# A hand-scheduled hybrid attention and state-space block on eight cores: another order of weight units and small steps, another weight layout, an eighth ring slot, constants made on chip, smaller last transfers

**Profiler page.** How to read it: one execution, slowest core, us unless ns; L and a number is a source line. 1 busy time by engine, 2 the same in 40 slices (tenths; PEclk the granted TensorE clock), 3 DMA queues, 4 the chain that set the end, 5 groups by cost and what they waited for, 6 DMA issues and landing times.

```text
span 350.3 us, 4323 instructions; the slowest of 8 cores (341.4 to 350.3 us)
## 1 busy us (share of the span) xinstructions
PE 311.9 (89%) x1714; PEld 171.2 (49%) x1714; DVE 180.0 (51%) x381; ACT 113.3 (32%) x181; POOL 9.2 (3%) x22
## 2 busy tenths in 40 slices
PE   0897899799999699999998879899997989999774
PEld 0682473274773277766435545332663663343442
DVE  3822878878803443089848950456998421310001
ACT  3721922868236814210610220540030730000021
POOL 0020000000000100001010000000000200000000
PEclk9999899999999989999999989959999999999998
DMA  7999999999999999895999866999989999999992
GB/s 204 320 324 332 329 342 324 322 332 327 341 319 307 322 328 342 286 309 190 309 316 346 287 230 250 325 298 342 302 318 301 327 340 334 344 338 341 345 369 97
DMA packets 17876, 108.23 MB, mean 309 GB/s; under 512 B 2368, under 2 KB 4032, under 8 KB 5696
## 3 DMA queue, kind: packets, MB, share of 16 engines
q1 hardware_dynamic: 17040, 107.16, 92.5%
q0 software_dynamic: 672, 0.58, 0.6%
q10 hardware_dynamic: 144, 0.21, 0.2%
HBM read 107.42 MB, written 0.52 MB: 308 GB/s over the span
## 4 chain that ended last, share of the span: by engine, by line
PE 52%; DMA 32%; DVE 8%; SPq 3%; issue 2%; ACT 1%; ACTq 0%
DMA ring<-in_w_units 24%; PE bank L654 23%; DMA early_slot<-in_w_units 8%; PE window L682 5%; PE window L684 5%; PE window L683 5%; DVE score_in L1212 3%; DVE top L1211 3%; PE scratch L766 3%; PE scratch L617 1%; PE bank L696 1%; SPq L566 1%; PE window L798 1%; PE window L811 1%; PE bank L711 1%
## 5 line engine op out<-in xcount | busy, mean ns | idle before, releaser
L654 PE MATMUL bank<-ring,x_own_fm 128*64 128x512 f32 (+1 forms) x464 | 104.2, 593 | 11.0 <-DMA ring<-in_w_units 11.0
L654 PEld LDWEIGHTS bank<-ring,x_own_fm 128*64 128x64 f32 x464 | 32.4, 142 | 69.8 <-issue 55.3
L682 PE MATMUL window<-w_hi,x_hi 128*128 128x512 f32 x128 | 51.9, 405 | 10.1 <-DVE x_lo L1182 10.1
L683 PE MATMUL window<-ring_lo,x_hi 128*128 128x512 f32 x128 | 51.0, 399 | 0.0
L684 PE MATMUL window<-w_hi,x_lo 128*128 128x512 f32 x128 | 50.9, 397 | 0.0
L682 PEld LDWEIGHTS window<-w_hi,x_hi 128*128 128x128 f32 x128 | 24.8, 194 | 20.0 <-issue 13.3
L1130 DVE TENSOR_TENSOR ring_lo<-ring,w_hi 128x2048 fp32r<-128x2048 f32 x7 | 16.0, 2291 | 34.2 <-ACT w_hi L894 34.2
L684 PEld LDWEIGHTS window<-w_hi,x_lo 128*128 128x128 f32 x128 | 24.7, 193 | 5.4
L683 PEld LDWEIGHTS window<-ring_lo,x_hi 128*128 128x128 f32 x128 | 24.8, 194 | 5.0
L894 ACT ACTIVATE w_hi<-ring 128x2048 fp32r<-128x2048 f32 (+1 forms) x8 | 14.4, 1803 | 29.0 <-DMA ring<-in_w_units 15.1
L1520 DVE TENSOR_TENSOR res<-bank,g_row 128x256 f32<-128x256 f32 (+1 forms) x3 | 1.5, 513 | 30.5 <-ACT squares_out L1099 30.5
(11 more groups left out here) (308 smaller groups left out, 392.0 us busy)
## 6 DMA issues: line engine op xcount, KB each, us to landing
ring<-in_w_units SPq DMA_DIRECT2D x75, 1024.0 KB, 16.8
late_ring<-in_w_units SPq DMA_DIRECT2D x8, 1024.0 KB, 18.5
early_slot<-in_w_units SPq DMA_DIRECT2D x6, 1024.0 KB, 20.4
last_ring<-in_w_units SPq DMA_DIRECT2D x6, 1024.0 KB, 12.5
x_raw<-in_x_rest SPq DMA_DIRECT2D x6, 448.0 KB, 20.3
ring<-in_w_units SPq DMA_DIRECT2D x4, 256.0 KB, 8.1
last_ring<-in_w_units SPq DMA_DIRECT2D x2, 512.0 KB, 28.7
x_raw_first<-in_x_rest SPq DMA_DIRECT2D x2, 448.0 KB, 7.9
```

The costliest lines, as they stand in the source:

```text
L654: last = mm(bank[OWN * half:OWN * half + OWN, 0:width], stationary(stream, row), w[:, k, width * half:width * half + width], start=row == ...
L682: mm(into, x_hi[:, row, tok], w_hi[:, here], start=row == 0, stop=False)
L683: mm(into, x_hi[:, row, tok], ring_lo[:, slot, here], start=False, stop=False)
```

**Old kernel.**

- Time, median of 3 runs: 346.32 us (345.82 to 347.78)
- Span of the profiled execution: 350.3 us, the slowest of 8 cores (341.4 to 350.3)
- TensorE busy: 311.9 us, 89% of the span
- VectorE, ScalarE, GpSimd busy: 180.0, 113.3, 9.2 us
- Moved by DMA: 108.23 MB, mean 309 GB/s
- Chain that ended last: TensorE 52%, DMA 32%, VectorE 8%, SyncE queue 3%, issue 2%, ScalarE 1%

**Computes.**

```
h = rms_norm(x, g_norm);  proj = h @ w_in          # 2048 -> 8784 columns
q, k, v, att_gate, q_idx, k_idx, w_idx, u, ssm_gate, merge = split(proj)
rotate part of q, k, q_idx, k_idx by position
score = sum_h relu(q_idx_h . k_idx / 8) * w_idx_h   # 16 index heads, chunk-causal (chunks of 64)
sel = top 128 keys of each query                    # 8 query heads, 2 key heads, softmax over sel
y_a = (attention * silu(att_gate)) @ w_att_out
s = gelu(s5_ssm(u));  s = s * sigmoid(s @ w_glu + b_glu)
y_b = (s * silu(ssm_gate)) @ w_ssm_out
gates = sigmoid(merge + b_merge)
out = rms_norm(x + (gates_0 * y_a + gates_1 * y_b) @ w_out, g_final)
```

**Patch.**

- Units: the order of use and the place of every small step are written out in one table, PLAN; the `u`, `kv` and key units are loaded LOAD_AHEAD places ahead of it. Window units come elsewhere in the order, and the distances at which their split and the x rows are made ahead (SPLIT_AHEAD, ROWS_AHEAD) differ.
- Slots: the ring has 8 slots, and window units may use the early slot and the last two as well. The early slot is given out once more, in the gap between the V steps and the scan's states. Memory for it comes from smaller constants and from tiles that now share memory (key_bias, qT, uT, gate_s, power_r and the wave tiles).
- Layout: w_units is stored as partition, unit, column in HBM, where it was unit, partition, column. A unit's 128 rows of 8 KB then lie 97 x 8 KB apart instead of next to each other. The opening unit is an array of its own.
- Constants: identity, fold, power and step patterns are made by GpSimd and VectorE; 448 fewer columns (224 KB) are loaded.
- The last two units are loaded in two and in five pieces. The result leaves in one transfer by SyncE.
- The first x rows are issued ahead of the first weight piece, the second ahead of the third. The key bias is loaded later.

```diff
-RING = 7
+RING = 8
...
-OWN_BEHIND = (4, 7, 3, 10, 5, 12, 11, 7)
-PE_DELAY = (0, 1, 2, 3, 7, 3, 1, 3)
-SPLIT_AHEAD = (6, 5, 5, 4, 7, 3, 4, 2, 7)
-ROWS_AHEAD = (5, 3, 3, 7)
-STEPS = {"first": ("first", 0, (0, 0, 0, 2, 3),
-             ("own_sum", "heads", "angles", "tables", "params")),
-         "q": ("q", 1, (2, 2),
-             ("q_out", "q_turn")),
-         "qidx": ("qidx", 1, (0, 2),
-             ("qidx_out", "qidx_turn")),
-         "powers": ("first", 0, (8, 9, 13, 13, 19, 19, 21, 24, 24),
-             ("vd0", "vm0 vd1", "vs0", "vm1 vd2", "vs1", "vm2 vd3", "vs2", "vm3", "vs3")),
-         "ssm": ("u", 0, (0, 4, 9, 10, 11, 11, 12, 13, 13, 17, 19, 19, 20, 25, 26, 26, 29),
-             ("sums", "u_out", "V0 V1", "V2 V3", "V4 V5", "V6 V7", "b_make", "c_make", "b_turn0 b_turn1", "state", "u_turn", "wave", "bu0 bu1",
-              "bu2 bu3", "z0", "z1", "y")),
-         "keys": ("key", 0, (1, 2, 4, 4, 4, 4, 4, 5, 8, 8, 8, 8, 8, 9, 11, 11),
-             ("keys_raw", "key_turn", "kidx_turn", "logit0 logit1", "logit2 logit3", "logit4 logit5", "logit6 logit7", "fold", "topk0",
-              "topk1", "topk2", "topk3", "topk4", "topk5", "topk6", "topk7 bias")),
-         "attention": ("kv", 0, (0, 5, 6, 7, 7, 7, 8),
-             ("kv_out", "k_turn0 k_turn1", "score0 score1 score2 score3", "turn0 turn1", "turn2 turn3 pv0 pv1", "pv2 pv3", "a_turn"))}
-
+PLAN = (
+    "u params angles", "qidx rates", "qidx", "qidx vd0 own_sum", "qidx tables heads", "qidx", "qidx vm0", "u", "qidx", "qidx qidx_out", "q", "q",
+    "q vd1", "u", "q vm1 vd2", "q sums qidx_turn vs0 q_out", "q vs1", "q", "q vm2 vd3", "u vm3 vs2", "ag", "ag", "ag", "ag", "ag vs3", "ag u_out V0",
+    "ag ag_out", "ag b_make V1 V2", "sg V3 V4", "sg V5", "kv V6 c_make b_turn0", "sg b_turn1", "sg V7", "m0", "m0 state u_turn q_turn sg_out wave",
+    "m0", "m0", "m0", "kv", "m0 sg_turn bu0", "m0 bu1", "m0 bu2 m0_out bu3", "m1", "m1", "m1", "m1 z0", "m1 z1", "m1", "kv", "m1 y", "m1",
+    "key m1_out", "m2 keys_raw key_turn", "m2 kidx_turn", "m2 logit0 logit1 logit2 logit3", "m2 logit4 logit5 logit6", "m2", "m2 logit7",
+    "m2 fold topk0 topk1 topk2", "m2", "m3", "m3", "m3", "m3 topk3", "kv topk4 topk5 m2_out", "m3", "m3",
+    "m3 topk6 kv_out k_turn0 topk7 bias k_turn1 score0 score1", "m3 score2 score3 turn0 m3_out turn1 turn2 pv0 glu_out", "glu turn3 pv1", "so0",
+    "so0 pv2 pv3 so0_out", "so1 a_turn so1_out", "so1", "ao0", "ao0 gain", "ao0 ao0_out", "ao0", "ao1", "ao1 ao1_out m_turn0", "ao1", "ao1", "wo0",
+    "wo0", "wo0 m_turn1 wo0_out", "wo0", "wo0", "wo0", "wo0", "wo0", "wo1", "wo1", "wo1 wo1_out", "wo1", "wo2 end_part", "wo2", "wo2",
+    "wo2 wo2_out end")
+LOAD_AHEAD = (0, 6, 4, 4, 8, 6, 6, 6, 1)
+SPLIT_AHEAD = (6, 3, 8, 4, 10, 8, 6, 3, 8)
+ROWS_AHEAD = (5, 8, 1, 7)
+SPARE = 1
+
+LAST_PIECES = (((0, 1024), (1024, 2048)), ((0, 512), (512, 1024), (1024, 1536), (1536, 1792), (1792, 2048)))
...
-    own = [(s, i) for s, n, *_ in STREAMS for i in range(n)]
-
-    load, work, at = own[:OWN_FIRST], own[:OWN_FIRST], OWN_FIRST
-    for unit, number, delay in zip(WINDOW, OWN_BEHIND, PE_DELAY):
-        some = own[at:at + number]
-        at += number
-        load += [unit] + some
-        work += some[:delay] + [unit] + some[delay:]
-    return load + own[at:], work + own[at:]
-
-
-LOAD, WORK = orders()
+    count, work, after = {}, [], []
+    for line in PLAN:
+        stream, *jobs = line.split()
+        count[stream] = count.get(stream, -1) + 1
+        work.append((stream, count[stream]))
+        after.append(jobs)
+    load = list(work)
+    for unit, ahead in zip(WINDOW + [("key", 0)], LOAD_AHEAD):
+        at = load.index(unit)
+        load.remove(unit)
+        load.insert(max(at - ahead, 0), unit)
+    return load, work, after
+
+
+LOAD, WORK, AFTER = orders()
+BANKED = [s for s, i in WORK if i == 0 and s not in ("u", "kv")]
...
+V_AT, STATES_AT, Y_AT, GAP = step_of("V7"), step_of("z1"), step_of("y"), 3
...
     last = WORK_AT[WINDOW[-1]]
     free = [-1] * (RING + 1) + [last] * LATE_SLOTS + [Y_AT + 1] * LAST_SLOTS
-    slot, behind, turn, turns = [], [], [], [0] * len(free)
+    slot, behind, turn, turns, in_gap = [], [], [], [0] * len(free), -1
     for unit in LOAD:
-        if WORK_AT[unit] >= U_OUT:
-            free[RING] = max(free[RING], Y_AT + 1)
-        n = free.index(min(free[:RING] if unit in SPLITS else free))
+        at = WORK_AT[unit]
+        if at >= U_OUT:
+            free[RING] = max(free[RING], V_AT + 1 if at <= STATES_AT - GAP else Y_AT + 1)
+        n = min((i for i in range(len(free)) if free[i] < at and (unit not in SPLITS or not RING < i <= RING + LATE_SLOTS)),
+                key=lambda i: free[i] - (SPARE if i >= RING and unit != LOAD[0] else 0))
+        if n == RING and V_AT < at <= STATES_AT:
+            in_gap = at
         slot.append(n)
         behind.append(free[n])
         turns[n] += unit != SPLITS[0]
         turn.append(turns[n])
-        free[n] = WORK_AT[unit]
-    return slot, behind, turn
-
-
...
-    w_units = np.empty((len(in_units), P, UNIT), np.float32)
+    w_units = np.empty((P, len(in_units), UNIT), np.float32)
+    w_first = np.empty((P, UNIT), np.float32)
     for n, (stream, i) in enumerate(in_units):
         w = whole[stream]
         k = UNIT // w.shape[2]
-        w_units[n] = w[:, k * i:k * i + k, :].reshape(P, UNIT)
+        w_units[:, n, :] = w[:, k * i:k * i + k, :].reshape(P, UNIT)
         if (stream, i) == SPLITS[0]:
-            w_units[n] = w_units[n].reshape(P, UNIT // 512, 512).transpose(1, 0, 2).reshape(P, UNIT)
+            w_first = np.ascontiguousarray(w_units[:, n, :].reshape(P, UNIT // 512, 512).transpose(1, 0, 2).reshape(P, UNIT))
...
-        n_c = 3 * P + OWN + HEAD_HALF + IDX_HALF
+        n_c = HEAD_HALF + IDX_HALF
         consts = new("consts", [n_c + 48 + 5 + KD * IDX_HEADS])
         pos_i = consts[:, n_c + 48:n_c + 53].bitcast(I32)
         w_heads = consts[:, n_c + 53:].rearrange("p (k n) -> p k n", k=KD)
         par_in = consts[:, n_c:n_c + 48]
-        ident, fold, power = (consts[:, i * P:(i + 1) * P] for i in range(3))
-        t_steps, freq = consts[:, 3 * P:3 * P + OWN], consts[:, 3 * P + OWN:n_c]
+        freq = consts[:, 0:n_c]
+        ident, fold, t_steps, power = (new(n, [width])[:, :] for n, width in (("ident", P), ("fold_rows", P), ("t_steps", OWN), ("power", 1)))
         ones = new("ones", [OWN])
         small = new("small", [35])
-        key_bias = new("key_bias_sb", [SEQ])
...
-        gate_s = new("gate_s", [2, P])
-        gate_sT = new("gate_sT", [QUADS, OWN])
+        gate_sT = w_heads.rearrange("p k n -> p (k n)").rearrange("p (q n) -> p q n", q=QUADS)
         qi_at = region(2 * KB)
         qi_tok = at("qi_tok", qi_at, [8, IDX_DIM])
         qiT_at, ki_at = region(2 * KB), region(4 * KB)
+        key_bias = at("key_bias_sb", ki_at, [SEQ])
...
-        ang_t, ang_kt, mag_c, turn_f, turn_a = (at(n, kv_at + 2 * KB * i, [512]) for i, n in enumerate(
-            ("ang_t", "ang_kt", "mag_c", "turn_f", "turn_a")))
+        ang_t, ang_kt, ang_s = (at(n, kv_at + 2 * KB * i, [512]) for i, n in enumerate(("ang_t", "ang_kt", "ang_s")))
+        mags = [at(f"mag_{c}", kv_at + KB * place, [512]) for c, place in enumerate((0, 2, 4, 10))]
         diag = at("diag", gates_at, [2, 2, 512], F32R)
-        power_r = new("power_r", [P], F32R)
+        power_r = at("power_r", score_in_at, [P], F32R)
...
+        early_lo = at("early_lo", u_tok_at, [UNIT], F32R)
         a_tok = at("a_tok", qiT_at, [HEAD_PAIRS, HD])
         aT_at = region(2 * KB)
         aT, u_own = at("aT", aT_at, [HEAD_PAIRS, P]), at("u_own", aT_at, [SSM_W])
-        uT = new("uT", [QUADS, OWN])
+        qT = at("qT", aT_at, [HEAD_PAIRS, P])
         u_blk = at("u_blk", gates_at + 4 * KB, [QUADS, 4, OWN])
         powers_at = region(16 * KB)
         powers = at("powers", powers_at, [2, PAIRS, P])
         last_ring = at("last_ring", powers_at, [LAST_SLOTS, UNIT])
+        last_lo = at("last_lo", powers_at, [LAST_SLOTS, UNIT], F32R)
...
+        def low_at(n):
+
+            if n < RING:
+                return ring_lo[:, n, :]
+            return early_lo[:, :] if n == RING else last_lo[:, n - RING - 1 - LATE_SLOTS, :]
...
-                sp.dma_start(ring[:, slot_of(SPLITS[0]), here], w_units[OWN_FIRST, P // 4 * k:P // 4 * k + P // 4, :].rearrange("r (s n) -> (r s) n", n=512)
+                sp.dma_start(ring[:, slot_of(SPLITS[0]), here], w_first[P // 4 * k:P // 4 * k + P // 4, :].rearrange("r (s n) -> (r s) n", n=512)
                              ).then_inc(piece_loaded[k], 16)
 
             def first_rows(c):
                 sp.dma_start(x_raw_first[:, PER * c:PER * c + PER, :], x_rest_in[c]).then_inc(x_loaded[c], 16)
 
+            first_rows(0)
             first_piece(0)
-            first_rows(0)
             first_piece(1)
+            first_rows(1)
             first_piece(2)
-            first_rows(1)
             first_piece(3)
```

(122 more changed lines are left out.)

**After the run.** The edit saved 3.3% of the run time.

The changed kernel takes 335.0 to 336.2 us. The ratio to the kernel before is 0.9671, 95% interval 0.9637 to 0.9705, so 11.4 us of 346.3 us are gone.

The account below looks back on a forecast made before the run. The prediction took the weight stream to bound the kernel. Slack 5.5 + constants 0.7 + last pieces 0.7 - new waits 1.0 = 5.9 us, so 346.3 - 5.9 = 340.4 us, range 333 to 347.

Parts of the forecast that it names:

- What bounds the kernel: Whole kernel: the weight stream bounds it, going slack where no slot is free, 11.0 us lost in three stretches.
- How much of the slack comes back: Three slack stretches: an extra slot and the new order recover half of the 11.0 us, 5.5 us.
- The floor: Whole kernel: TensorE's 311.9 us, 10.05 us before its first matmul and 5.3 us behind its last make 327.3 us.
- Constants: Weight stream: 0.23 MB fewer to load, worth 0.7 us.
- last pieces: End of kernel: smaller pieces let about 0.7 us of the final 32 matmuls (3.70 us) overlap.
- result transfer: End of kernel: one transfer instead of two is worth nothing.
- new waits: Between tiles that now share memory: may cost 1 us.
- the opening: Start of kernel: the opening order moves the first matmul but not the stream's end, 0.
- The way to the other side: Weight reads from HBM: far-apart rows at 322 GB/s cost 9 us more, 349 us; slower by over 0.5% 0.13.

**Why the prediction had the direction and half of the size.**

**Main cause.** The kernel is bound by its stream of weights, and the change removes the stretches in which that stream stood still for want of a free slot. A kernel with only the new weight layout takes the time of the kernel before (ratio 1.0011); its slowest core needs 343.1 us and its DMA engines lose 11.1 us (idle share times length) between 148 and 270 us. In the changed kernel the slowest core needs 333.3 us and they lose 1.4 us. So 9.7 us of stream account for 9.8 us of span. Over the whole span they lose 22.0 and 11.9 us; what is left, the time in which data moved, is 321.1 and 321.4 us, so the stream itself became no faster. Kernels in between lie between, within 2 us of this line: with the rest of the change but the old order and seven slots 18.7 us lost over the span and 342.0 us of span, with the old order and eight slots 15.3 us and 338.2 us, with the new order and seven slots 15.1 us and 336.5 us.

That a slot was missing shows in the kernel before. TensorE ends the second `kv` unit at 163.52 us, and only then does SyncE issue the load that waits for this unit's slot; the loads under way had run out:

```profile
150.72 2.04 SPq L566 DMA_DIRECT2D ring<-in_w_units  x2
...
163.55 0.33 SPq L566 DMA_DIRECT2D ring<-in_w_units  x1
```

```profile
160.00:162.00 2.00, 2.00 (x11) 1.65 (x9) 1.93 (x7) 0.00 (x0) 0.00 (x0) 1.00 0.69 291
162.00:164.00 2.00, 2.00 (x11) 1.20 (x11) 1.93 (x6) 0.00 (x0) 0.00 (x0) 1.00 0.05 20
164.00:166.00 2.00, 2.00 (x12) 0.65 (x10) 1.65 (x8) 0.00 (x0) 0.78 (x2) 1.00 0.45 78
```

The columns of such a line: stretch, its length, busy time and instructions of TensorE, its weight loads, VectorE, ScalarE and GpSimd, granted clock, share of the DMA engines, GB/s. At 216 us it is the same behind the key unit: it ends at 215.8 us, the next load is issued at 215.84 us, and from 216 to 218 us the DMA share is 0.00.

**What bounds the kernel: right.** The forecast said that the weight stream bounds it, and that it goes slack at 148 to 166 and 200 to 220 us. In the profile of before these stretches have DMA shares of 0.77, 0.65 and 0.66, in that of after 1.00, 0.99 and 0.98, and the end of the chain is a transfer in both.

**How much of the slack comes back: the step that failed.** The forecast took half of the 11.0 us that it read there, 5.5 us, as the gain by slot and order, without a row for the half. Nearly all of it came back: 0.3 us are left in those stretches. By the ratios to the kernel before, the changed kernel with old order and seven slots gives 0.9938; the eighth slot takes that to 0.9776, which is 1.6% or 5.6 us; the new order takes it to 0.9671, another 1.05% or 3.6 us. Together 9.2 us, where 5.5 were forecast. By the intervals the two parts are known to about 2.7 us each and their sum to 1.7. In the other sequence the slot, put in last, adds about 3 us (336.5 against 333.3 us on the slowest core at the full clock). Without the slot 3.2 us are lost, without the order 3.6, without both 9.2: more than the sum, which suggests that each covers in part for a lack of the other, but the intervals do not settle it.

**Why a new order gives room (argued).** Two lines of the chain of waits of the kernel before, with the second `kv` unit and the own unit behind it:

```profile
152.40 0.43 PE window L682
...
163.52 3.58 PE bank L654 x16
```

A window unit holds TensorE for 11.1 us and frees one slot at its end. An own unit holds it for 1.9 us. The stream brings a unit in 3.2 us (1 MB at 331 GB/s). With k own units to one window unit the two sides are even at 11.1 + 1.9 k = 3.2 (k + 1), so k is 6. The first two `kv` units stood four places apart in the order of use, with three own units between. From the start of the first at 135.0 us to the end of the second TensorE took 28.5 us and used five units, 16 us of stream; 12.5 us of stream, four units, would have had to be held in slots. No slot was free, and the stream ran dry at about 161 us, until the unit ended. They are now eight places apart, with seven own units between:

```profile
121.94 0.43 PE window L671
...
159.90 1.87 PE bank L643 x8
```

From 121.9 to 159.9 us TensorE uses nine units, 28.8 us of stream in 38.0 us: 9.2 us, three units, have to be held, and there is one slot more to hold them. That the spacing of these units is the active part of the order is argued from these rows. The runs show that the order as a whole is worth 3.6 us at eight slots, and that putting the index scores together again in the changed kernel costs nothing (335.8 us); the spacing was not changed by itself.

**The floor: too high a reading of it.** The forecast added TensorE's busy time to the opening and the tail, 327.3 us, called it a floor and the two sides nearly balanced. The changed kernel, with 333.3 us, stays above it, so the figure did not bind; but with its own numbers the same sum is 321.3 us (304.4 busy, 11.5 ahead, 5.4 behind the last weight matmul, where the forecast had 5.3 counted in the same way; two short matmuls of the norm follow). The busy time taken was of the slowest core of one execution, 311.9 us; other cores of the same execution had 303.5 to 310.9, and the changed kernel has 304.3 to 305.4. Part of the 311.9 us was matmuls at half the clock while TensorE had time to spare. A busy time that contains a fallen clock is no floor.

**Constants, last pieces, result transfer, new waits.** The forecast had 0.7 us for the constants, 0.7 for the last pieces, 1.0 against it for new waits between tiles that share memory, and nothing for the result transfer and the opening: 0.4 us. All that is neither slot nor order is worth 2.1 us (ratio 0.9938, 0.0062 of 346.3), 1.0 to 3.3 by its interval. So this term was too small as well, by 1.7 us; whether the new waits cost anything was not separated. TensorE's work behind the landing that the chain names at the end went from 3.70 to 3.25 us, 0.45 where 0.7 was forecast, and the result transfer took 3.0 us before and 3.1 after, as forecast. The rest was not taken apart. One candidate is the early slot, which is now given out once more from the end of the V steps: with the old order and seven slots the share at 148 to 166 us is 0.97, without the new rule it was 0.75. The loss of stream from 148 to 270 us falls from 11.1 to 9.1 us in that kernel, about as much as the 2.1 us, and in its table of slots seven units in a row (the last two of `m0`, the first five of `m1`) are loaded one use earlier than before.

**The way to the other side: it did not come.** The forecast put 349 us on rows of a unit lying far apart in HBM. The layout alone changed nothing (0.9977 to 1.0045), and the rate from 40 to 80 us is 333 GB/s after the change and 331 before. The Trainium skill, DMA: Bandwidth & Descriptors, Latency and other measured facts, has copies slow down where the rows of a tile lie large powers of two apart in HBM (to 164 GB/s at 2 MiB and 103 at 4 MiB, against 214 with 4 KiB added to the 4 MiB). Here the rows are 97 x 8 KB = 776 KB apart, no power of two, and the trace agrees in that nothing is lost (333 against 331 GB/s); what 1 MB would have cost no run here shows.

**What to carry to other kernels.**

Where a stream of loads is bound to slots, look for slices in which its share falls while the consumer is busy: here nearly all of that time came back (11.0 us to 0.3), not half of it, once slots and order let the stream run ahead. Compare, for each expensive unit and the cheap ones up to the next, how long the consumer holds the slots with how much the stream could bring, and try expensive units spaced evenly. A slot more and a better order work on the same loss, so measure them together and do not add single gains. Don't take the busy time of the slowest core as a floor before its clock has been looked at.

**What was not expected of the hardware.**

The clock of TensorE fell to half its rate among the matmuls of the index scores, after waits for ScalarE (0.8 us from 224.6 us, 0.7 us from 226.5 us, with the clock still full). In the kernel before, core 5:

```profile
230.00:236.00 6.00, 6.00 (x12) 1.87 (x12) 3.27 (x6) 2.59 (x5) 0.00 (x0) 0.50 0.99 307
```

PE counts as busy for all six microseconds with twelve matmuls, at 1.2 instead of 2.4 GHz. The Trainium skill, TensorE: Matmul & The Clock Gate, What's actually happening, has the array's clock passed at either half or full rate by how busy the engine has been; this trace agrees, with 0.50 here and 1.00 from 222 to 226 and from 240 to 245 us. With the old order and eight slots it looked like a cost of some 3 us, on a core that ended at 338.2 us where the others took 332.6 to 335.0. In the changed kernel it was none: with the steps put together there the clock was 0.63 from 212 to 226 us on one core, and that core ended at 332.4 us, among its neighbours (331.4 to 332.8). Also new was that the place of a transfer's rows in HBM, contiguous or 776 KB apart, makes no difference to a stream of 331 to 333 GB/s (ratio 1.0011).
